# Expert units taken in pairs of 512 moving columns, and two norms split before their inverse is known

### What is the reference?

```python
def rms_norm(x, g):
    return x * lax.rsqrt(jnp.mean(x * x, axis=-1, keepdims=True) + RMS_EPS) * g

def swiglu_ffn(x, norm_g, w_gate, w_up, w_down):      # D_FF = 2816
    xn = rms_norm(x, norm_g)
    return (jax.nn.silu(xn @ w_gate) * (xn @ w_up)) @ w_down

def s5_layer(x, ..., norm_g, w_in, ...):
    u = rms_norm(x, norm_g) @ w_in
    ...

def moe_ffn(x, norm_g, w_router, b_router, w_gate, w_up, w_down):
    xn = rms_norm(x, norm_g).reshape(b * t, d)
    top_v, top_i = lax.top_k(xn @ w_router + b_router, 2)
    gates = jax.nn.softmax(top_v, axis=-1)
    combine = jnp.sum(jax.nn.one_hot(top_i, 8) * gates[..., None], axis=1)
    for e in range(8):                                  # D_FF_EXPERT = 2816
        h = jax.nn.silu(xn @ w_gate[e]) * (xn @ w_up[e])
        out = out + combine[:, e:e + 1] * (h @ w_down[e])
    return out
```

### What does the change do?

- Expert units go in pairs: a pair's gate and up product is 24 matmuls whose moving operand is 2 x 256 columns, one bank of the accumulator holds it, the silu, the product, the transposes' evictions and their split work on both units at once. The slots of a pair are an even distance apart, and a fourth buffer holds the high parts of gate and up. TensorE's order is: transposes of pair s - 1, gate and up of pair s, down of both units of s - 1.
- The rows of the next expert are asked for in pair 3 and turned in pairs 8 and 9 of 11 (before: in unit 10, and units 16 and 17 of 22); their scaling is done in two halves.
- The inputs of the dense gate and of the state space layer are no longer normalised before they are split. Each block of 128 features is multiplied by its gain and split when its residual sum is done; the inverse root is multiplied into the gate before the silu, into the hidden block, and into the state space input as it leaves the accumulator (which VectorE does in place of a ScalarE copy).
- The order of the first two steps of the state space loop is changed, and the samples' end states are computed behind the first of them.

```diff
-SLOT = (6, 7, 5, 0, 1, 2, 3, 4)
-GU_BANK = [j % 3 for j in range(NF - 1)] + [1]
-J_INDEX, J_GATHER = 10, 16
+SLOT = (6, 7, 0, 5, 1, 2, 3, 4)
+NPR = NF // 2
+GU_BANK = [j % 3 for j in range(NPR - 1)] + [1]
+J_INDEX, J_GATHER = 3, 8
...
+    def pair_lo(p):
+
+        return (more_lo[:, 0:2, :], ring_lo[:, 0:6:5, :], ring_lo[:, 1:3, :], ring_lo[:, 3:5, :])[p % 4]
...
-            def gate_up(f):
...
+            def gate_up(p):
+
+                e, j = p // NPR, p % NPR
+                for f in (2 * p, 2 * p + 1):
+                    if first and f < AHEAD:
+                        pe.wait_ge(S["first_lo"], f + 1)
+                    else:
+                        pe.wait_ge(S["chunk_lo"], at(NF, C_MOE + f + 1))
...
+                hi, lo = wg_pair(p), pair_lo(p)
+                o = ps[:, GU_BANK[j], :].rearrange("p (u c) -> p u c", u=2)
                 for k in range(KD):
                     c = slice(k * 256, (k + 1) * 256)
-                    mm(o, xg_hi[:, e % 2, k, :], hi[:, c], start=(k == 0), stop=False)
-                    mm(o, xg_hi[:, e % 2, k, :], lo[:, c], start=False, stop=False)
-                    m = mm(o, xg_lo[:, e % 2, k, :], hi[:, c], start=False, stop=(k == KD - 1))
+                    mm(o, xg_hi[:, e % 2, k, :], hi[:, :, c], start=(k == 0), stop=False)
+                    mm(o, xg_hi[:, e % 2, k, :], lo[:, :, c], start=False, stop=False)
+                    m = mm(o, xg_lo[:, e % 2, k, :], hi[:, :, c], start=False, stop=(k == KD - 1))
                 m.then_inc(S["mgu"], 1)
...
-            for s in range(units + 2):
-                e, j = s // NF, s % NF
-                if s < units:
+            pairs = units // 2
+            for s in range(pairs + 1):
+                e, j = s // NPR, s % NPR
+                if s:
+                    turn(s - 1)
+                if s < pairs:
                     gate_up(s)
-                if 1 <= s <= units:
-                    turn(s - 1)
-                if s >= 2:
-                    down(s - 2)
-                if s >= units:
+                if s:
+                    down(2 * s - 2)
+                    down(2 * s - 1)
+                if s >= pairs:
                     continue
...
+        def weighed_high(i, k, sem):
+
+            act.wait_ge(S[sem], k + 1)
+            to, of = xn_hi_at[:, k, :], x[:, k, :]
+            if i == 2:
+                to, of = to.rearrange("p (t i) -> p t i", t=TS), of.rearrange("p (i t) -> p t i", t=TS)
+            a(to, of, ACT.Copy, scale=gains[i][:, k:k + 1]).then_inc(S["xn_hi"], 1)
...
-            for s in range(units + 2):
-                e, j = s // NF, s % NF
-                if 1 <= s <= units:
+            for s in range(units // 2 + 1):
+                e, j = s // NPR, s % NPR
+                if s:
                     silu(s - 1)
-                if s >= 2:
-                    turned_high(s - 2)
-                if e and j == 2:
+                if 2 * s + 2 < units:
+                    gate_up_high(2 * s + 2, at)
+                if e and j == 1:
                     result(e - 1)
-                if s < units and e + 1 < ne and j - 2 in (J_GATHER, J_GATHER + 1):
-                    gathered(e + 1, j - 2 - J_GATHER)
-                if s + 2 < units:
-                    gate_up_high(s + 2, at)
-                if 1 <= s <= units:
-                    down_high(s - 1)
+                if s:
+                    turned_high(s - 1)
+                    down_high(2 * s - 2)
+                    down_high(2 * s - 1)
+                if 2 * s + 3 < units:
+                    gate_up_high(2 * s + 3, at)
+                if 2 * s < units and e + 1 < ne and j - 1 in (J_GATHER, J_GATHER + 1):
+                    gathered(e + 1, j - 1 - J_GATHER)
...
+        def weighed_low(i, k):
+
+            dve.wait_ge(S["xn_hi"], KD * i + k + 1)
+            to, of, hi = xn_lo_at[:, k, :], x[:, k, :], xn_hi_at[:, k, :]
...
+            V.scalar_tensor_tensor(out=to, in0=of, scalar=gains[i][:, k:k + 1], in1=hi, op0=ALU.mult, op1=ALU.subtract
+                                   ).then_inc(S["xn_lo"], 1)
...
         for mch in range(8):
             dve.wait_ge(S["wo_mm"], mch + 1)
+            V.tensor_tensor(x[:, mch, :], x[:, mch, :], ps[:, mch % 4, 0:T], ALU.add).then_inc(S["wo"], 1)
+            if mch == 7:
+                weighed_low(1, mch)
             chunk_low(mch + 2)
-            V.tensor_tensor(x[:, mch, :], x[:, mch, :], ps[:, mch % 4, 0:T], ALU.add).then_inc(S["wo"], 1)
+            if mch < 7:
+                weighed_low(1, mch)
         dve.wait_ge(S["act"], 16 * 9)
-        norm(1, True)
+
+        def gate_scaled(f):
+            dve.wait_ge(S["gu_mm"], 2 * f + 1)
+            V.tensor_tensor(sg[:, f % 2, :], ps[:, f % 3, 0:T], rstd, ALU.mult).then_inc(S["gr"], 1)
 
         def h_chunk(f):
             dve.wait_ge(S["gsil"], f + 1)
             dve.wait_ge(S["gu_mm"], 2 * f + 2)
-            V.tensor_tensor(hT[:, f, :], sg[:, f % 2, :], ps[:, 3 + f % 3, 0:T], ALU.mult).then_inc(S["h"], 1)
+            link(V.tensor_tensor(hT[:, f, :], sg[:, f % 2, :], ps[:, 3 + f % 3, 0:T], ALU.mult))
+            V.tensor_tensor(hT[:, f, :], hT[:, f, :], rstd, ALU.mult).then_inc(S["h"], 1)
...
         for f in range(NF):
-            for w in range(2):
-                chunk_low(C_GU + 2 * f + w + 2)
-            h_chunk(f)
+            if f == 0:
+                chunk_low(C_GU + 2)
+                inverse(1)
+            gate_scaled(f)
+            if f:
+                chunk_low(C_GU + 2 * f + 2)
             if f >= 2:
                 hidden_low(f - 2)
+            chunk_low(C_GU + 2 * f + 3)
+            h_chunk(f)
...
-        norm(2, True, True)
...
+            weighed_low(2, mch)
+
+        inverse(2)
...
+            dve.wait_ge(S["u_mm"], quad + 1)
+            V.tensor_tensor(u[:, quad, :], ps[:, 4 + quad % 2, 0:T], rstd, ALU.mult).then_inc(S["u"], 1)
...
```

More of the change, by code:

```diff
@@ L152 @@
 M_RT = M_XN + 3 * D
-N_RT = 960
+N_RT = 944
 M_S = M_RT + N_RT
@@ L263, in build @@
     now_id = v(M_RT + 800, 3, EXPERTS_A_LOOP, 4)
[L264 to L267, removed]
+    row_to, row_of = (v(M_RT + 848 + o, NE).bitcast(I32) for o in (0, 8))
+    found, row_f = v(M_RT + 864, NE, 4), v(M_RT + 896, 1)
+    tok_rms, tok_inv = v(M_RT + 900, 3), v(M_RT + 904, 3)
+    gain_row = v(A_SP, D)
     logit_rows, wrg = v(M_XG, 384), v(M_XG + 384, KD, 32)
@@ L274, in part, with wg_pair @@
         return split[:, o:o + n].rearrange("p (k c) -> p k c", k=chunks)
-    xg_hi, xg_lo = (part(x, 2 * KD).rearrange("p (e k) c -> p e k c", e=2) for x in ("xg_hi", "xg_lo"))
-    ht_hi, ht_lo, wd_hi = part("ht_hi", 2), part("ht_lo", 2), part("wd_hi", 2)
+    xg_hi = part("xg_hi", 2 * KD).rearrange("p (e k) c -> p e k c", e=2)
+    xg_lo = xg_lo_at
+    ht_hi, ht_lo = part("ht_hi", 2), part("ht_lo", 2)
+    wd_hi = chunk_hi
+    def wg_pair(p):
+        at = 2 * ((p + 1) % 2)
+        return part("wg_hi", 4)[:, at:at + 2, :]
     def wg_hi(f):
-        return part("wg_hi", 2)[:, f % 3, :] if f % 3 < 2 else chunk_hi[:, :, :].rearrange("p a b -> p (a b)")
+        return wg_pair(f // 2)[:, f % 2, :]
     yn = v(M_YN, D)
@@ L495, in _ @@
         for f in range(2, MSLOTS - 1):
-            sp.wait_ge(S["unit"], U_PRE - MSLOTS + f + 1)
+            sp.wait_ge(S["unit"], U_PRE - MSLOTS + max(f, 3) + 1)
             unit_load(f, f)
         sp.wait_ge(S["unit"], U_PRE)
+        sp.wait_ge(S["act"], 16 * ACT_STORES)
         sp.dma_start(gain_row, dr["grow"]).then_inc(S["const"], 16)
@@ L543, in project, with project_split @@
             return m
-        def project_split(out, c, run=None, hi=xn_hi_at):
+        def project_split(out, c, run=None, hi=xn_hi_at, x_lo=xn_lo_at):
             n, part, _, _ = split_chunk(c)
@@ L946, in s_out @@
             m.then_inc(S["y_mm"], 1)
-        for quad in range(10):
+        norm_sum(2, 7)
+        u_chunk(0)
+        turn_b(0)
+        lag_blocks(0)
+        u_chunk(1)
+        s_in(0)
+        turn_b(1)
+        lag_blocks(1)
+        s_in(1)
+        for quad in range(2, 10):
             if quad < 8:
@@ L1045, in gate_up, with turn @@
                 m.then_inc(S["mgu"], 1)
[L1047 to L1052, removed]
+            def turn(p):
+                pe.wait_ge(S["mh"], at(NPR, p + 1))
+                if p:
+                    pe.wait_ge(S["mt_lo"], at(NPR, p))
+                for u2 in range(2):
+                    m = nc.tensor.transpose(ps[:, 5, u2 * CAP:(u2 + 1) * CAP], he[:, u2, :], ident)
+                m.then_inc(S["mt_mm"], 1)
@@ L1305, in _ @@
             if c >= 3:
+                weighed_high(1, c - 3, "wo")
                 square(1, c - 3, "wo")
+        weighed_high(1, 7, "wo")
         square(1, 7, "wo")
-        act.wait_ge(S["act"], 16 * 9)
-        norm(1)
-        input_high(xn_hi_at, 1)
         for f in range(NF):
-            for w in range(2):
[L1314 to L1318, removed]
+            chunk_high(C_GU + 2 * f + 2)
+            if f == 0:
```

(127 more changed lines are left out.)

163 lines of the change are left out of this document (69 added, 94 removed).

### Where does the old version spend its time?

How to read it: one execution, slowest core, us unless ns; L and a number is a source line. 1 busy time by engine, 2 the same in 40 slices (tenths; PEclk the granted TensorE clock), 3 DMA queues, 4 the chain that set the end, 5 groups by cost and what they waited for, 6 DMA issues and landing times.

```text
span 1517.8 us, 27531 instructions
## 1 busy us (share of the span) xinstructions
PE 1392.7 (92%) x10456; PEld 1248.8 (82%) x10456; DVE 1106.0 (73%) x1628; ACT 844.7 (56%) x1285; POOL 352.7 (23%) x385
## 2 busy tenths in 40 slices
PE   5997688789999889895999999999999999999994
PEld 4755337789999778885999999999999999999994
DVE  4258844575564578753889898888988898989883
ACT  2222433434433355443777777777777777777772
POOL 3122220289989301000002003012030030300000
PEclk9998689899999989996999999999999999999997
DMA  7532627335566644163799999999999999999980
GB/s 264 196 111 82 183 88 291 115 142 208 208 225 227 218 150 157 58 255 132 268 368 347 385 354 377 370 346 380 360 372 371 356 369 371 353 379 360 373 322 16
DMA packets 67772, 398.76 MB, mean 263 GB/s; under 512 B 8242, under 2 KB 29810, under 8 KB 39730
## 3 DMA queue, kind: packets, MB, share of 16 engines
q1 hardware_dynamic: 57106, 366.59, 63.6%
q0 software_dynamic: 9088, 29.37, 6.5%
q10 hardware_dynamic: 1440, 0.96, 0.2%
HBM read 379.94 MB, written 16.95 MB: 261 GB/s over the span
## 4 chain that ended last, share of the span: by engine, by line
PE 83%; DVE 9%; ACT 3%; issue 2%; DMA 1%; ACTq 0%; SPq 0%; POOL 0%; DVEq 0%; POOLq 0%
PE ps L1042 11%; PE ps L1044 11%; PE ps L1043 11%; PE ps L1066 5%; PE ps L1067 5%; PE ps L1065 5%; PE ps L554 5%; PE ps L556 5%; PE ps L555 5%; PE ps L542 4%; PE ps L873 1%; PE ps L875 1%; PE ps L874 1%; PE ps L1052 1%; PE ps L893 1%
## 5 line engine op out<-in xcount | busy, mean ns | idle before, releaser
L1043 PE MATMUL ps<-ring_lo,split 128*128 128x256 f32 x1056 | 298.2, 282 | 0.0
L1042 PE MATMUL ps<-split 128*128 128x256 f32 x944 | 268.8, 285 | 1.5 <-DVE split L2101 1.5
L1044 PE MATMUL ps<-split 128*128 128x256 f32 x944 | 268.3, 284 | 0.0
L1548 DVE TENSOR_TENSOR ring_lo<-ring,chunk_hi 128x1024 fp32r<-128x1024 f32 x100 | 142.2, 1425 | 148.5 <-ACT chunk_hi L1123 148.2
L2046 DVE TENSOR_TENSOR ring_lo<-ring,split 128x2048 fp32r<-128x2048 f32 x88 | 201.6, 2290 | 38.2 <-ACT split L1421 37.7
L1043 PEld LDWEIGHTS ps<-ring_lo,split 128*128 128x128 f32 x1056 | 201.7, 191 | 4.9
L1123 ACT CAST chunk_hi<-ring 128x1024 fp32r<-128x1024 f32 x100 | 104.7, 1048 | 180.3 <-PE ps L556 146.0
L1042 PEld LDWEIGHTS ps<-split 128*128 128x128 f32 x944 | 181.5, 192 | 6.1 <-issue 1.9
L556 PE MATMUL ps<-xn_lo,chunk_hi 128*128 128x288 f32 x608 | 183.9, 302 | 0.0
L1044 PEld LDWEIGHTS ps<-split 128*128 128x128 f32 x944 | 181.5, 192 | 0.0
L1421 ACT CAST split<-ring 128x2048 fp32r<-128x2048 f32 x88 | 169.4, 1925 | 0.0
(11 more groups left out here) (366 smaller groups left out, 3365.3 us busy)
## 6 DMA issues: line engine op xcount, KB each, us to landing
ring<-wmoe SPq DMA_DIRECT2D x132, 1536.0 KB, 8.8
arena<-wmoe SPq DMA_DIRECT2D x44, 1536.0 KB, 8.7
ring<-wpre SPq DMA_DIRECT2D x41, 1536.0 KB, 6.7
ring<-ck SPq DMA_DIRECT2D x40, 128.0 KB, 3.2
s_b<-arena POOLq DMA_DIRECT2D x8, 640.0 KB, 3.9
arena<-s_b SPq DMA_DIRECT2D x8, 640.0 KB, 4.8
arena<-cv POOLq DMA_DIRECT2D x32, 128.0 KB, 2.5
ring<-cv POOLq DMA_DIRECT2D x32, 128.0 KB, 2.9
```

The costliest lines, as they stand in the source:

```text
L1042: mm(o, xg_hi[:, e % 2, k, :], hi[:, c], start=(k == 0), stop=False)
L1043: mm(o, xg_hi[:, e % 2, k, :], lo[:, c], start=False, stop=False)
L1044: m = mm(o, xg_lo[:, e % 2, k, :], hi[:, c], start=False, stop=(k == KD - 1))
L1548: V.tensor_tensor(ring_lo[:, n % RING, w], ring[:, n % RING, w], chunk_hi[:, c % 2, :], ALU.subtract).then_inc(S["chunk_lo"], 1)
```

### How long did it take before?

| | before |
|---|---|
| time, median of 3 runs | 1517.95 us (1514.96 to 1520.3) |
| the profiled execution: its time, its span | 1519.51 us, 1517.8 us |
| busy share of the span: TensorE, weight loads, VectorE, ScalarE, GpSimd | 92%, 82%, 73%, 56%, 23% |
| 1000 to 1200 us (experts): TensorE, VectorE, ScalarE busy of 200 us | 200.00, 179.34, 146.69 |
| 1000 to 1200 us: granted clock, share of DMA, GB/s | 1.00, 0.97, 365 |
| two transposes of one line, one unit apart (L1052) | 1002.37 and 1006.74 us |
| an expert unit's load, median from issue to landing | 8.8 us |
| 520 to 530, 530 to 540, 540 to 550 us: granted clock | 0.79, 0.84, 0.69 |

### Did it help?

New time over old: 0.977, so faster.

The changed kernel took 1482.57 us (median of 4 runs, 1480.46 to 1483.39) against 1517.06 us: ratio 0.977, 95% interval 0.975 to 0.979, or 34.5 us faster. The two profiled executions span 1517.8 and 1481.5 us.

| stretch, us | before | after | difference |
|---|---|---|---|
| start to the first output projection matmul | 246.23 | 249.57 | +3.3 |
| from there to the last down matmul | 274.30 | 262.52 | -11.8 |
| from there to the first gated output matmul | 106.97 | 94.30 | -12.7 |
| from there to the first expert matmul | 87.36 | 82.87 | -4.5 |
| from there to the end | 802.94 | 792.24 | -10.7 |

A forecast was written before the change was run, and what follows sets the result against it. TensorE was taken to bound the experts without stopping, and to stand still for norm and split ahead of dense gate and state space stage. Terms -10, -14, +4 and -19 sum to -39 us: 1479 us, range 1456 to 1509.

The forecast's parts named there:

- Two waits of 12 and 16 us, less 2 us each, worth 10 and 14 us: Ahead of dense gate and state space stage: splitting chunks as finished removes all but about 2 us each, -10 and -14.
- The state space wait: TensorE standing still 16 us, from the square root's table to the first transpose, during norm and split; forecast -14 us.
- 4 us lost to late weight splits: Added VectorE multiplications of gate, hidden and state space blocks by the inverse mostly hide under matmuls; +4 us allowed.
- 24 matmuls of 0.23 us for 48 of 0.12 us: 26 us a run, of which the transfers allow 19 us: Experts: a pair saves 0.24 us, single transposes 0.05 to 0.1; about 0.3 us x 88 = 26 us, counted as -19.
- The transfers' limit: Experts: weight transfers, already 0.97 busy, allow perhaps three quarters of the pairs' 26 us gain: -19 us.
- Slower because a pair's first load comes late, 1604 us: Experts: slots free late, each pair waits 1.2 us, 106 us replaces the gain of 19; held unlikely, slower overall 0.06.

### Why was the prediction right, and where its terms were wrong?

- **The outcome.** Forecast were 1479 us and a range of 1456 to 1509 us; measured were 1482.57 us. The main cause is the wait for two norms that TensorE no longer stands through: from the output projection to the gated output the profiled execution got 24.5 us shorter (381.27 to 356.82 us), of 36.3 us between the two spans. With the dense input normalised first again the kernel took 17.1 us more, with the state space input normalised first again 8.1 us more. That the sum came so close is in part luck: the experts gave 10.7 us in place of 19, while the stretch between the gated output and the experts gave 4.5 us that were not forecast.
- **Two waits of 12 and 16 us, less 2 us each, worth 10 and 14 us.** Measured between equal matmuls were 11.2 us for the dense one and 12.8 us for the state space one. That the waits go was right, and the sizes are close, but what they consist of was misread. The 12 us ended at the matmul of the last block, while TensorE had begun the first block 4.7 us earlier; the 16 us ended at a product inside the state space loop, not at its first transposes, and TensorE had worked in between. TensorE's idle time fell by 6.4 and 6.1 us only; the other 4.8 and 6.7 us came from the same matmuls at a higher clock (0.86 to 1.00, and 0.76 to 0.88). The forecast names the clock behind the second wait, but gives it no term.
- **The state space wait was credited to the split alone.** With the normalisation put back alone the state space stretch grew by 6.7 us, with the old order of the loop put back alone by 8.3 us, together more than the 12.7 us that the change took off it. Without the new order VectorE works on the samples' end states while TensorE waits for the scaled input; without the split the reordered products start at the first block; and in either kernel the clock was lower up to the loop's first output product, 0.81 in place of 0.88. The forecast left the reordering out.
- **4 us lost to late weight splits.** That size fits, though the profile of the kernel before hides it. From the dense layer's second product to the last down matmul the kernel before took 228.1 us in its profiled execution and the changed one 227.5 us. But that execution of the kernel before stood 4.4 us for late weight splits of its own; with only its experts' operands moved, its dense layer took 224.2 us there, and the changed kernel with the dense input normalised first and without the multiplications took 223.1 us. All eight kernels with the multiplications took 227.4 to 227.7 us: 3.1 to 4.6 us more than these two executions.
- **24 matmuls of 0.23 us for 48 of 0.12 us: 26 us a run, of which the transfers allow 19 us.** This term failed, though the stage did get 10.7 us shorter. Two things were wrong in it. The price of a pair came from single differences of starts, which the trace gives to 0.01 us, and it took 0.12 and 0.23 us as facts of 256 and 512 columns. They also depend on where the operands lie, and the change moved them by 64 bytes. At the changed places, units one at a time had steps of 0.1175 us and two took 8.64 us, pairs 0.231 us and 8.50 us; 64 bytes lower, units took 0.119 us and 8.74 us, pairs 0.236 us and 8.68 us. So the pairs are worth 0.06 to 0.14 us each, not 0.3. With units one at a time at the changed places the kernel took 4.1 us more (1486.63 us), its expert stage 3.4 us more; at the places 64 bytes lower units (1493.07 us, a single run) and pairs (1492.56 us) are not told apart. The place of the operands was worth 10.0 us to the changed kernel.
- The Trainium skill (TensorE: Matmul & The Clock Gate, section "Back-to-back issue gap") gives an isolated matmul N / 2.4 ns and 2.5 ns more at the full clock. By that formula a doubled width saves only those 2.5 ns: an estimate of 24 x 2.5 ns x 88 = 5.3 us for the stage. The runs agree in that little is saved, and differ in the steps themselves: 117 to 119 ns where the formula gives 109 ns, and 231 to 236 ns where it gives 216 ns. For a stream of weight loads and matmuls the same section puts about 131 ns at 512 columns in the formula's place; no run here came near that.
- **The transfers' limit.** The forecast left a quarter of the pairs' gain to it. No run changes the transfers alone, but nothing shows that they took it: in pairs in which no work for the next expert falls, TensorE's matmuls follow each other without a gap, and the transfers' share fell from 0.97 to 0.94. What took a part of the gain was VectorE: in the pair in which it scales the next expert's rows, its hidden product came up to 1.4 us late. With nearly all of that scaling left out the kernel took 1477.72 us, 4.9 us less. The last pair adds 3.3 us from the last transpose to the end (22.6 to 25.9 us), since two down products are left to do there and not one.
- **Slower because a pair's first load comes late, 1604 us.** It did not happen. Loads landed after 8.6 us, and of 200 us TensorE was busy for 198.7.
- **Left out of the forecast:** the stores of the output's first values now wait for the first gather, and the scaling ahead of the first expert is done in halves. The gather lands after 4.2 us in place of 6.7 us; with the stores put back it took 6.8 us, yet the kernel's time, 1483.16 us, did not move beyond its spread. Also left out are two moves of other work: GpSimd prepares the state space layer earlier, and the first input matrix is asked for earlier, for whose load TensorE had waited 2.7 us before. No run puts these two back alone.

What stays open is which property of the operands' places sets the spacing. Moving the experts' operands of the kernel before up by 64 bytes left its experts at 803.3 us. The changed kernel differs from it also in that the low parts of the rows lie apart from the high ones, and in the buffers of gate and up. Within the changed kernel with its operands 64 bytes lower the step was 0.234 us where the low parts of the weights had moved along, and 0.237 to 0.238 us where they had not.

### What carries over to other kernels?

Where a matrix product only waits for a norm's scale, apply the gain and split the input block by block, and multiply the scale in behind the product; then look at what else stands between the scale and its first use, since a reordering there was worth 5.2 us here where the split was worth 8.1. Price a wait between equal matmuls, before and after, and keep TensorE's idle time apart from the lower clock that goes with it: here each was about half. A change that repacks on-chip memory can speed up or slow down every matmul by 1 to 2%: measure a new loop order at the same operand places, before crediting the order. In a stage in which an engine is 90% busy, an extra of up to 1.4 us once an expert shows up on the critical engine.

### What was not expected of the hardware?

The same matmuls, at a granted clock of 1.00 and with TensorE hardly idle, followed each other by 0.1175 or 0.119 us (256 columns) and by 0.231 or 0.236 us (512 columns), by a shift of their operands of 64 bytes in each partition. All six kernels with pairs at the unshifted places had pairs of 8.50 or 8.51 us; the shifted one had 8.68 us, and its ordinary pairs differ by slot (8.62 to 8.77 us). After the wait for the norm's sum TensorE's clock fell to its lower level for a stretch of a few microseconds, whose place differed between kernels with the same work: 0.83 or 0.66 of the full clock in 10 us of the same work. With GpSimd at work beside it, VectorE's split of one input block took up to 0.9 us, where it took 0.37 us before.
